# GpSimd adds the two gated projections in VectorE's place, and the orders of steps are made anew

### What does this kernel compute?

```python
D_MODEL, BATCH, SEQ, DEPTH = 1024, 8, 4096, 1
...
h = rmsnorm(x, norm_g[l])
proj = jnp.einsum('bsd,de->bse', h, w_in[l])
q, k, v, z_a, u_b, v_b, z_b, g_a, g_b = jnp.split(proj, pts, axis=-1)
y_a = stick_breaking_attention(q, k, v) * jax.nn.silu(z_a)
y_b = spatial_gating(jax.nn.gelu(u_b), jax.nn.gelu(v_b),
                     sgu_ln_g[l], sgu_ln_b[l], w_spatial[l], b_spatial[l]) * jax.nn.silu(z_b)
p_a = jnp.einsum('bse,ed->bsd', y_a, w_up_a[l])
p_b = jnp.einsum('bse,ed->bsd', y_b, w_up_b[l])
merged = jax.nn.sigmoid(g_a) * p_a + jax.nn.sigmoid(g_b) * p_b
x = x + jnp.einsum('bsd,de->bse', merged, w_out[l])
...
return rmsnorm(x, final_norm_g)
```

### What does the change do?

The sum of the two gated products is made by GpSimd, with the same operands and the same output. It stands on GpSimd's queue between the powers of the layer norm and those of the output's norm of the same tile. Every wait for the semaphore `v_m` becomes one for `g_m`. VectorE's stream "rest" has one step less for each sum, and the four tables of steps are other tables (the same steps of each stream in another merging; the streams themselves keep their own order). The set of banks that VectorE empties early is not changed.

```diff
 PE_ORDER = unpacked(
-    "44f2a4f2a18f2a8f2a8f2a3f2a4f2a12f2a4f2a4f2a4f2a5f2a8f2a2faoa4f2a3fo2a3fo2a4fo2a4f2a4f2a4f2a5f2a8f2a"
+    "44f2a2f2a20f2a7f2a9f2a3f2a4f2a12f2a4f2a4f2a4f2a5f2a8f2a2faoa3f2a3fo2a4fo2a4fo2a4f2a4f2a4f2a5f2a8f2a"
...
 DVE_ORDER = unpacked(
-    "6re3rer4e5re2r7er2e7r2e3p3e2rererp3ereprep2eperpr2e2p3e2r2pe2rp2e2p3eperpr2ep2erxeryx2e2xey2pepy2rpy"
+    "6re3rer4e3re2rer2er6e6reperprep3e2reprer2e2p3e2reperpr2e2p3erprpeprere2p3eperpr2ep2erxeryxexexye2pep"
...
@@ pe_fill
                     if m == 0 and c in (0, 6, 7):
-                        e.wait_ge(v_m, 8 * t + (6, 7, 8)[(0, 6, 7).index(c)])
+                        e.wait_ge(g_m, 8 * t + (6, 7, 8)[(0, 6, 7).index(c)])
@@ act_empties, and dve_empty for "u" and "v"
-                    e.wait_ge(v_m, 8 * t)
+                    e.wait_ge(g_m, 8 * t)
@@ dve_rest
-            elif kind == "pa" and m > 0:
-                yield from dve_add(e, t, m - 1)
-            elif kind == "pb" and m == 7:
-                yield from dve_add(e, t, 7)
@@ dve_empty
             if m >= 2:
-                e.wait_ge(v_m, 8 * a + m - 1)
+                e.wait_ge(g_m, 8 * a + m - 1)
             e.tensor_tensor(out=tm[(2 * m + h) % 4], in0=bank(*x), in1=gate(g), op=ALU.mult).then_inc(v_f, 1)
@@
-    def dve_add(e, t, oc):
-        emptied(e, "pa", t, oc)
-        emptied(e, "pb", t, oc)
-        e.tensor_tensor(out=mT3[:, oc, :], in0=tm[(2 * oc) % 4], in1=tm[(2 * oc + 1) % 4], op=ALU.add).then_inc(v_m, 1)
-        yield 1
@@ pool_main
             for b in (0, 2):
                 e.wait_ge(v_ln, NLN * t + LN["vr", b])
                 e.tensor_tensor(out=c_vr(b, 2), in0=c_vr(b, 2), in1=nh, op=ALU.pow).then_inc(g_vr, 1)
+            for oc in range(8):
+                pool_add(e, t, oc)
             for b in range(4):
                 blk = 4 * t + b
...
+    def pool_add(e, t, oc):
+        emptied(e, "pa", t, oc)
+        emptied(e, "pb", t, oc)
+        e.tensor_tensor(out=mT3[:, oc, :], in0=tm[(2 * oc) % 4], in1=tm[(2 * oc + 1) % 4], op=ALU.add).then_inc(g_m, 1)
```

More of the change, by code:

```diff
@@ L35 @@
 PE_ORDER = unpacked(
-    "44f2a4f2a18f2a8f2a8f2a3f2a4f2a12f2a4f2a4f2a4f2a5f2a8f2a2faoa4f2a3fo2a3fo2a4fo2a4f2a4f2a4f2a5f2a8f2a"
[L37 to L49, removed]
-ACT_ORDER = unpacked(
[L51 to L60, removed]
@@ L61 @@
-DVE_ORDER = unpacked(
-    "6re3rer4e5re2r7er2e7r2e3p3e2rererp3ereprep2eperpr2e2p3e2r2pe2rp2e2p3eperpr2ep2erxeryx2e2xey2pepy2rpy"
[L63 to L76, removed]
@@ new lines @@
+    "44f2a2f2a20f2a7f2a9f2a3f2a4f2a12f2a4f2a4f2a4f2a5f2a8f2a2faoa3f2a3fo2a4fo2a4fo2a4f2a4f2a4f2a5f2a8f2a"
+    "2faoa3f2a3fo2a2f2o2a6f2a3f2a2f2a2f2a6f3ao2aoa2o4f2a4f2a3f2afa2fa3f2a6f2a3f2a4f3o2a3f2a3f2a4f2a2f2a7f"
+    "2a3f2afo2faofafaoa2f2a2f2a2f2a9f2a3f2a4f2o2a2fo2a4f2a2f2a2f2a3f2a6fafa2f2a4f3o2a3f2a3f2a3f2a2f2a2f2a"
+    "3f2a6f2a3f2afo2f2ao2fo2a3fo2a3f2a2f2a2f2a4f2a6f2a2f2a2of2a3f2o2a3f2af5a2fafa2faf2a2f2a5f3o2a3fo2a3f"
+    "2a3f2a2f2a2f2a6f2a2f2afo2fo2a3f2o2a3f2a2f2a4f2a3f2a5fo2a3f2o2a2f2a3f2a5f2a2faoa2f2aoa2f2a5f2a5f3a2fa"
@@ new lines @@
+    "2o2f2a2fo6a5f2a2fa2fo2a3fo2a3f2a3f2a5f4aof2o2a3f2a2f2a2f2a4f3a2f2o2a3f2a3f2a2f2a4f2a3f2a5fo2a3f2o2a"
+    "2f2a3f2a5f2a2faoafafo2a3f2a4f2af2a6f4ao2fo2a2fo4a3f2a2f2a3fa2f2a2fo2a3fo2a3fo2a3f2a3f2a5f4aof2o2a3f"
+    "2a4f2a2f2a2f2a4f2afa3fo2a3f2o2a4f2a4f2a2f2af2a2f2a4f2o2a3fo2a3f2a5f2a4f2a2f2a2fao3fo2afo6a2f2a3f2a2f"
+    "2a5f2o2a3fo2a3f2a2f2a2f2a5fa2f2a3f2o2a3fo2a3f2a3f2a3f2afafa4f2a3f2a4fo2a3f2o2a2f3afa3f2a3f2a5f2a2fao"
+    "3f2afoao2ao2a2f4a3faf2a2f2ao3f2afo2ao4a3f2a2f2a6faf2a2fo2a3f3o2a3f2a3f2a3f2a3f2a6f4ao2fo2a3fo2a3f2a"
@@ new lines @@
+    "2f2af2a2f2a6fa2f2a5f2o2afo2aoafa3f2a3f2a5f2a5f2af2a2o2a2fo2a4f2a3f2a2f2a3f2a3f2a3fa2f2a4f2o2a3f2o2a"
+    "3f2a3f2a3f2a3f2a3f2a4f4ao3f2o2a3fo2a3f2a2f2a3f2a3f2a3f2a6f3a6f2o2a2f2o2a2f2a2f2a6f2a3f2afafaf2af2af"
+    "2o2f2a2f2o6a3f2a2f2a7f2a4fa2f2a5fo2f3o2a3f2a3f2a3f2a3f2a3f2a3f2a3fafa2f2a4f2o2a3f2o2a3f2a3f7afa4fa3f"
+    "2ao2fo2ao2ao2a2f2a8f3a2fa4f2a4f4ao3f2ao5fo2ao10f2a6fa4f4o32f")
+ACT_ORDER = unpacked(
+    "2re2re2r5erer6er2aeraea4er2e2ar4e2aere2araeae2a3er2a2e2ar2e2a2eaearae3ar4ae2ae4aer2a2e2a2er2a2e2a2ea"
+    "earae3ar4ae2ae5aereae2a2e4ar10ae2r2er3aeae3aer7ae2areaeae2ae2ara2ra2e2aear3aeae2are10aere3a2e2areaea"
+    "e2aeae3ae5ae4ae5a2e4ae2ae2ae2ae4ae4aeaea2e2ar2ear2e3a3r2a3re2a2e2rerae3ae2ar2er2ae2aer2ae2rae13aeae"
+    "3a2e4a2e4ae6ar2e4a2e8ar3ar3ar2ar2e2ar2e3a3ea3ra2e3a2r3eaeae2rareareae4aear2ere2ae2are10ae2ae2ae2ae6a"
+    "er4ae2ae6a2e4a2e8ar3ar3ar2ar2e2ar2e3a3ea3ra2e3a2r3e2a2ea2rear2aere4ar2ar3er2ae2ae10ae2ar2ae2ae2ae2ae"
+    "6a2e5are3ae2ae6ar3ar2ar3a2e4ar2ar3e2a2er2ae2r2are3reae2raera2erae3aeaerere4aer13aeae2ae2ae2ae3ar3a2e"
+    "2ae2ae2ae2ae8ar3ar3ar2a2e3a2ra2ea2r2a3re2aeae2rea2eae2r5ar4aer2e5ae2ar3er4ae2ar8ae2ae2ae2ae2ae2ar2ae"
+    "2ae6a2e4a2e9ar2ar2ar3a2e2ar2a2er2a2rare2ra2r3eae3ar2aere2r2aeaeaeaera2er2ae2ae2ar6a2e2ae2ae2ae2ae3ar"
+    "ar2ae6ae2ae2ae6ar2ar3ar2a2e2a2r2eae2ar2e2a2r2e2a3e2ra2ea3r3a2r2e5ae2ar2ere2ae2ae10a2e4aer2a2e2a2e4a"
+    "2e4arar8arar2ar4a2e7ar2aera2ra2e5a2e2r2a3e2ra2eae3rar3e3ar3ear5arer4a2e2a5e2ae2a4e4r")
@@ new lines @@
+DVE_ORDER = unpacked(
+    "6re3rer4e3re2rer2er6e6reperprep3e2reprer2e2p3e2reperpr2e2p3erprpeprere2p3eperpr2ep2erxeryxexexye2pep"
+    "y2rpy2pe2rp2e2p3eperpr2ep2erxerxe2x2ey3peyr3pe2pep2rep3xyxerey2rereprpe3peperper2e2pep2exr2x2pype2pe"
+    "pe4rpere2pereprex2e2xepr2eyrpe3pe4pe2rp2exrxerx2epey3pe2pe3p2epepep2exexexepy4pe2pepepe2pepepep3exex"
+    "e2xpr3pryr3pe3r2pe3r2p4re3rp4re5rprp3r2xer2x2rp2ey3rp3rp2rp2rp2rprp4er2p3rpe2pe2p3xexe4pyp2e3pepe2pe"
+    "p2e2x2e2x3pypep2epe2pepererexe2xeprp2r2p2erpr2p3rprx3rx3rpyp4re3rperprp3rp4reprprp4r2xe2rx3rp2rp2rp"
+    "2rp2rprp4er2p3rexex2pepepy3p2e2p2e3xe5pepe2pe2xe2py2pep2epe2pepererexe2xeprp2r2p2erpr2p3rprx3rx3r2py"
+    "e4rp3reprprp3rp4r2eprprp3rp4rxre2r2x2rp2rp2rpr2p3erprep2rpepepx3e2x3pepey5p2e2pe3xe4pep2e4p2ep2ex2e"
+    "2xpereypreprperpr2pr2pr2p2e2x3rxp4repe3rprp7rperprp7reprp6rp2rxer2x2rep2ry2rp2rpr2p2er2p2e2rprpepxep"
+    "2xepe5p2e3p3epxexex3pepype2pep3e3pe2p2erxere2xeprp2r3p2r2e4pe3rp3rerp3rprxe3r3x3repyrprp3rp4rper2prp"
+    "3rp2rpr2prpxre2r2x2rep2rp2rprp3erpre2rpepe5p2e4xpepy2pe2pep2e4pepepe3xe5p3e2pepe3p2erpere2re4xpr2ey"
+    "2r3pe3rpe4r2p3r2p4re3rprprp2rp2xerx4rperprp3rp2rp3rep2rp2rp4rprp5ep4rpepepxexe2xpepype5p2epepep2e4p"
+    "2e4x3p2e2p2e2pepepe2rpeprere2prp2r2e4xp3r2py4rp3r2pre3rp3r2eprprp3rp4rpe2rp3rp2rp2r2xer2x2rp2rp2rp2r"
+    "pr2p3erep3r2p2e3p2e2p2exe3xp2epy2pepe3p2e2pepep3e2pepexex2e2xpr2e2r3p2r3prpr3p2e2peprx2r3x4rpy3rprep"
+    "6reprprp3rp4re2prprp3rp2rpe3re2rep2rp4rxrx3e2xpre3r7p4xy19e2r2ere3r2e2r")
@@ L77 @@
 SP_ORDER = unpacked(
-    "15fq5f3q4f2z2f2z8fq4d9fq4fq4f4d3fq6fq5fy2fz2fy2fzyz4dqyz6fq7fyfz3f2dyzq3fy3fzf2dqyfz9f2dqyz6f2dqyfz"
-    "10f2dqyz4f2dyfzq11f2dfyqz9f2dyqz5f2dyqfz2fdyz2fq2d2fdyfz2fq3f2dfdyz5fq2d3fdyz2f2dq2fdyz6f2dqfdyz5f2d"
-    "q3fdyz4f2d3fq3fdyfz5f2dq2fdyfz3f2dfq6fdyzf2dfq5fdyz5f2dfq6fdyzf2dfq7fdyz4f2d7fdy6f2d4fdy8f2d6fdy11f")
+    "15fq5f3q7f2zf2z9fq4d6fq2fq9f4dq6fq5fy2fzfy3fzyz4dqyz6fq9fy2f2dzyzq2fy2f2dfzy2fzq10f2dyqz11f2dq2fyfz"
+    "6f2dqfyz11f2dyzq10f2dqyfz5f2dyqz3f2dyfqz3fdy3fzfq2f2dfdyz5fq2d3fdyz2f2dq2fdyz4fq2f2dfdyz6f2dq3fdyz2f"
@@ L81 @@
+    "2dq4fdyz4f2dq5fdyfz2f2dq3fdyfz6f2dqfdyfz4f2dfq2fdyfz3f2dfq5fdyz2f2d4fq3fdyfz4f2d6fdy5f2d5fdy5f2d4fdy"
+    "16f")
 BY_VECTOR = (
@@ L234, in build_nc @@
     a_za, a_sx = sem("a_za"), sem("a_sx")
-    v_yb, v_m, v_os, a_os, g_or, v_fin = sem("v_yb"), sem("v_m"), sem("v_os"), sem("a_os"), sem("g_or"), sem("v_fin")
+    v_yb, g_m, v_os, a_os, g_or, v_fin = sem("v_yb"), sem("g_m"), sem("v_os"), sem("a_os"), sem("g_or"), sem("v_fin")
     def c_ss(blk):
@@ L1225, in dve_empty @@
             if a > 0 and j >= 4:
-                e.wait_ge(v_m, 8 * a)
+                e.wait_ge(g_m, 8 * a)
             e.tensor_copy(out=xbuf(j), in_=bank(*x)).then_inc(v_f, 1)
```

### What does the profiler show before the change?

One profiled execution on the slowest core, in us unless ns is written; L12 is line 12 of the kernel. 1 busy time (PEld: TensorE's weight loads), 2 busy tenths in 40 slices (PEclk: granted clock), 3 DMA queues, 4 the chain that ended last, 5 costly groups with the idle time before them and its releaser, 6 DMA issues.

```text
span 1635.7 us, 26473 instructions; the slowest of 8 cores (1622.3 to 1635.7 us)
## 1 busy us (share of the span) xinstructions
PE 1418.8 (87%) x7287; PEld 564.4 (35%) x7287; DVE 1200.3 (73%) x1676; ACT 1143.2 (70%) x1420; POOL 157.9 (10%) x164
## 2 busy tenths in 40 slices
PE   2659998989899889889989888998998899899787
PEld 1324343334333333333333333333333333333233
DVE  2324566767669967886797698789779879878965
ACT  2224777878779777976895687688579668768951
POOL 2101111011001001100110010011011001101101
PEclk9779999989999999999999999999999999899998
DMA  9697776556634225333534334443354344336332
GB/s 189 183 151 140 160 160 135 122 102 139 131 100 171 85 97 196 135 96 109 198 120 124 137 133 162 148 181 104 108 204 155 107 153 152 117 125 226 142 135 91
DMA packets 123806, 229.87 MB, mean 141 GB/s; under 512 B 49808, under 2 KB 88080, under 8 KB 116496
## 3 DMA queue, kind: packets, MB, share of 16 engines
q1 hardware_dynamic: 80448, 195.66, 36.8%
q0 software_dynamic: 43216, 32.51, 12.4%
HBM read 202.05 MB, written 53.35 MB: 156 GB/s over the span
## 4 chain that ended last, share of the span: by engine, by line
PE 60%; ACT 12%; DVE 9%; issue 9%; DMA 8%; POOL 1%; DVEq 0%; ACTq 0%; SPq 0%; POOLq 0%
PE ps L726 11%; PE ps L681 8%; PE lp L787 8%; PE ps L819 7%; PE ps L759 6%; PE ps L749 5%; DVE ring L1361 4%; ACT ring L1010 4%; PE ps L719 4%; PE lp L791 3%; PE ps L684 3%; PE ps L713 2%; ACT L L1020 2%; DMA U<-x 2%; PE lp L801 2%
## 5 line engine op out<-in xcount | busy, mean ns | idle before, releaser
L1010 ACT ACTIVATE ring<-lp 128x1024 f16<-128x1024 f32 x576 | 563.4, 1028 | 191.1 <-PE lp L787 149.2
L1353 DVE TENSOR_TENSOR ring<-ring 128x1024 f16<-128x1024 f16 x500 | 341.9, 686 | 111.6 <-ACT ring L1010 104.2
L1361 DVE TENSOR_TENSOR ring<-ring,X 128x4096 f16<-128x4096 f16 x144 | 324.3, 2285 | 49.8 <-ACT X L1026 49.7
L726 PE MATMUL ps<-U 128*128 128x512 bf16 x1024 | 249.0, 390 | 7.1 <-DVE U L1095 4.0
L787 PE MATMUL lp<-q,kT 64*128 64x512 bf16 x1152 | 214.8, 414 | 30.3 <-ACT ring L1010 17.9
L681 PE MATMUL ps<-U 128*128 128x512 bf16 x768 | 183.4, 390 | 19.7 <-ACT kT L858 17.4
L819 PE MATMUL ps<-ring,dvb 128*64 128x512 f16 x1152 | 152.9, 396 | 32.1 <-DVE ring L1361 31.6
L726 PEld LDWEIGHTS ps<-U 128*128 128x128 bf16 x1024 | 96.5, 100 | 145.8 <-issue 48.1
L749 PE MATMUL ps<-U 128*128 128x512 bf16 x512 | 129.7, 395 | 8.9 <-DVE U L1276 4.7
L787 PEld LDWEIGHTS lp<-q,kT 64*128 64x128 bf16 x1152 | 68.1, 138 | 197.3 <-issue 195.7
L719 PE MATMUL ps<-U 128*128 128x512 bf16 x512 | 124.2, 388 | 4.9 <-ACT U L882 4.2
(11 more groups left out here) (102 smaller groups left out, 1501.6 us busy)
## 6 DMA issues: line engine op xcount, KB each, us to landing
U<-w_s SPq DMA_DIRECT2D x64, 768.0 KB, 4.8
U<-w_s SPq DMA_DIRECT2D x42, 1024.0 KB, 6.2
U<-x SPq DMA_DIRECT2D x60, 512.0 KB, 6.3
out<-U POOLq DMA_DIRECT2D x32, 512.0 KB, 3.5
hT_s<-U SPq DMA_DIRECT2D x8, 1024.0 KB, 8.0
U<-hT_s SPq DMA_DIRECT2D x8, 1024.0 KB, 8.1
dvb<-dv_s SPq DMA_DIRECT2D x20, 256.0 KB, 3.6
dvb<-dv_s SPq DMA_DIRECT2D x36, 128.0 KB, 3.5
```

Source lines behind the costliest of these rows:

```text
L726: ins = e.matmul(ps, lhsT=w[:, o + c * 128:o + (c + 1) * 128], rhs=hT3[:, c, :], start=(c == 0), stop=(c == 7))
L1010: e.activation(out=ring[:, k % NRING, :], in_=ZP[TICK["z", k] % 2], func=AF.Sigmoid, scale=-0.125).then_inc(a_sig, 1)
L1353: e.tensor_tensor(out=ring[:, k % NRING, :], in0=ring[:, (k - 1) % NRING, :], in1=ring[:, k % NRING, :], op=ALU.mult).then_inc(v_pr, 1)
L1361: e.tensor_tensor(out=ring[:, k:k + 4, :], in0=ring[:, k:k + 4, :], in1=Xb[s % 4].unsqueeze(1).to_broadcast([128, 4, 1024]), op=ALU.mult). ...
```

### What were the times without the change?

| | us |
|---|---|
| median of 3 runs (lowest to highest) | 1636.43 (1635.35 to 1637.06) |
| profiled execution, its own time | 1637.29 |
| its span, slowest core | 1635.7 |
| span of the eight cores | 1622.3 to 1635.7 |
| TensorE busy | 1418.8 (87%) |
| VectorE busy | 1200.3 (73%) |
| ScalarE busy | 1143.2 (70%) |
| GpSimd busy | 157.9 (10%) |

### Did it help?

The edit saved 1.1% of the run time.

| | before | after |
|---|---|---|
| median, us | 1636.68 (1635.35 to 1637.06, 4 runs) | 1617.35 (1614.76 to 1625.5, 4 runs) |
| ratio of the times, 95% interval | | 0.9891 (0.986 to 0.9921) |
| profiled execution, its own time | 1637.29 | 1625.5 |
| spans of the eight cores | 1622.3 to 1635.7 | 1601.4 to 1623.8 |

The kernel became 1.1% faster; 1637 us had been predicted, with a range of 1625 to 1649. In some executions one die or both run visibly slower, whatever the kernel; every time and ratio in this document leaves those out.

What follows compares the result with a forecast made beforehand. The prediction took TensorE to set the pace where the change acts, with VectorE following closely. Its terms summed as 1636.4 - 2.5 + 1.5 + 1.5, about 1637 us, with a range of 1625 to 1649.

Steps and rivals of the forecast that it cites:

- a quarter of the 27 us freed on VectorE: The faster side: shorter TensorE waits for scaled weights and emptied banks, giving 1629 us; chance of faster 0.36.
- -2.5, +1.5 and +1.5 us: Terms added to 1636.4 us: VectorE time freed, last addition later on GpSimd, both engines hindering each other in SBUF.
- waits for the scaled weights: TensorE's waits on VectorE in the attention, 31.6 us in all, named the largest on VectorE that touch TensorE.
- The 27 us taken off VectorE: 64 additions of about 0.42 us leave VectorE; its chain share, 9 parts in 100, gains 2 to 3 us.
- Hindrance between the engines: VectorE and GpSimd both reading SBUF, with VectorE's large products filling much of its time: 1 to 2 us lost.
- A sum that meets nothing: A 128x512 addition on GpSimd, estimated at 1.2 us, 75 us in all, well within GpSimd's idle time.
- The later last sum: Before the output projection: last addition 0.8 us later, up to 6 us over eight tiles, mostly hidden, 1.5 us lost.
- The move by itself: Moving the additions from VectorE to GpSimd, all terms together: forecast at +0.5 us.

### Why was the prediction wrong?

**The main cause.** The kernel became faster through the new tables of steps, and not through the move of the sums. With the new tables and the sums left on VectorE it took 0.9834 of the time before (0.9814 to 0.9855), 27 us less; with the old tables and the sums on GpSimd 1.002 (1.0004 to 1.0036), 3 us more; with both, as the change has it, 0.9891. The move costs about 9 us of what the tables bring (by the intervals of the two ratios, 3 to 15). And of the tables it is the first 1214 us that count: with new tables there and old ones behind, and the sums on VectorE, the ratio was 0.9835; with the halves exchanged the times were 1635.4 and 1640.5 us, beside a median of 1634.9 for the kernel before.

**The step that failed: the tables had no term.** The prediction took the new orders as a servant of the move. They were to hide a latency, or to turn a quarter of the 27 us freed on VectorE into shorter waits of TensorE for scaled weights and emptied banks, and that was its only way to a faster kernel (1629 us; the terms give 1629.6). The sum had -2.5, +1.5 and +1.5 us, all for the move, and none for four tables rewritten over nearly their whole length. Measured, that missing term is -27 us. The profile before had room for it: TensorE, which does the same work in either order, stood idle for about 90 of the 890 us between its 1196th and its 5336th matmul, and for 73 of the 301 us before them (core 3). Its waits for the scaled weights, which the prediction named as the largest on VectorE, stayed: 31.6 us before and 32.5 after. The ones that fell were others, above all those for ScalarE's logarithms (37.6 us before, 21.0 after), and no term looked at them. With the new orders alone that stretch of 890 us fell to 874.6 us on the same core, of which TensorE's idle time is 12.6 (90.7 to 78.0) and its busy time 2.7. Over the whole span, in means over the six cores of each kernel with complete records, 13.4 of 22.7 us lie in the busy time of the same matmuls, with a mean granted clock of 0.958 before and 0.965 with the new orders. The mean clock doesn't explain the gain: new tables for the first part alone gained as much at a mean of 0.961, and the halves exchanged gained nothing at 0.962.

TensorE's two waits, for ScalarE's logarithms before and after, and for the scaled weights after (pages):

```profile
L801 PE MATMUL lp<-L,cstb 128*128 128x512 f16 x272 | 78.3, 412 | 38.2 <-ACT L L1020 37.6
L801 PE MATMUL lp<-L,cstb 128*128 128x512 f16 x272 | 76.4, 407 | 21.5 <-ACT L L1020 21.0
L819 PE MATMUL ps<-ring,dvb 128*64 128x512 f16 x1152 | 151.6, 393 | 33.6 <-DVE ring L1351 32.5
```

**The 27 us taken off VectorE: right in length, wrong in value.** 64 sums of 0.42 us were gone, and VectorE's busy time didn't fall (1200.3 and 1201.1 us), since its products that read two operands from SBUF grew by 25 us. Of the gain of 2.5 us put down for them, nothing is to be seen in the times.

**Hindrance between the engines: the mechanism was right, the size wasn't.** 1 to 2 us had been set. With GpSimd's sums cut to 16 of 512 columns and all waits kept, the kernel with the new tables went from 0.9891 to 0.9834 of the time before, so the full sums cost about 9 us, and VectorE's ring products were back at 688 ns in place of 727. In the trace after, 69 of the 500 ring products and 14 of the 144 scalings overlap a sum, and they alone hold the 25 us. A sum that meets nothing takes 1.15 us, as estimated from the one larger row of GpSimd (1.2); but the mean is 1.61, since many wait for VectorE, and VectorE for them. The timeline of the kernel after (its slowest core) has a scaling of 2.28 us on VectorE, a sum on GpSimd and a scaling behind it (VectorE's two scalings take 5.44 us together and not 4.5; the sum 3.07):

```profile
572.13 5.44 DVE L1351 TENSOR_TENSOR ring<-ring,X 128x4096 f16<-128x4096 f16 x2
572.36 3.07 POOL L1437 TENSOR_TENSOR U<-U 128x512 bf16<-128x512 f16 x1 [7.17 <-DVE U L1242]
```

A product of 0.69 us that begins while a sum runs takes 1.33:

```profile
582.97 1.15 POOL L1437 TENSOR_TENSOR U<-U 128x512 bf16<-128x512 f16 x1 [7.55 <-DVE U L1242]
...
583.34 1.33 DVE L1343 TENSOR_TENSOR ring<-ring 128x1024 f16<-128x1024 f16 x1
```

And at the end of the last tile, where VectorE's products take one operand from PSUM, neither waits for the other:

```profile
1595.22 1.15 POOL L1437 TENSOR_TENSOR U<-U 128x512 bf16<-128x512 f16 x1 [0.93 <-DVE U L1242]
1595.76 0.69 DVE L1242 TENSOR_TENSOR U<-ps,ring 128x512 f16<-128x512 f32 x1
...
1596.59 1.15 POOL L1437 TENSOR_TENSOR U<-U 128x512 bf16<-128x512 f16 x1 [0.23 <-DVE U L1242]
1596.62 0.69 DVE L1242 TENSOR_TENSOR U<-ps,ring 128x512 f16<-128x512 f32 x1 [0.17 <-PE ps L749]
```

The Trainium skill, "SBUF — State Buffer", section "Who interferes with whom", has this as a rule: a VectorE instruction with two SBUF inputs contends with a GpSimd instruction that reads SBUF, one with at most one such input does not (outside VectorE's 2-port modes), the shared port pair is an exclusive lock, and the order of issue decides who is blocked. By that rule the trace agrees in all three places: 5.44 us for two scalings, 1.33 for a product, and 0.69 for one that reads PSUM. Had I gone through VectorE's rows with it, the 666 us of ring work (products and scalings, both operands in SBUF) would have stood out as the largest part that a sum can hit.

**The later last sum: the mechanism was right, the size wasn't.** 0.8 us later per tile was forecast, most of it hidden, 1.5 us lost. The trace after shows TensorE waiting 6.1 us for GpSimd's sums, in six waits, against 0.2 us before; so less was hidden than I thought, and it can be part of the 9 us. In the last tile it was 0.86 us, where the kernel before had 0.17:

```profile
1599.62 8.59 PE L759 MATMUL ps<-U 128*128 128x512 bf16 x39 [0.86 <-POOL U L1437]
```

With 16 columns there was one such wait, of 0.8 us. How the 9 us divide between this wait and VectorE's longer products was not tried.

**The move by itself** was forecast at +0.5 us and measured at about +3 with the old tables and +9 with the new. The forecast of the change as a whole failed by leaving out a term, and was off by less in those that it had.

**What stays open** is which of the differences in the first 1214 us of the tables carries the gain. On one core 8.5 us of it are there by TensorE's 355th matmul, done at 131 us before and at 122 us after. Two marks of the new order are in the traces: TensorE's idle time ahead of the carries, the matmuls that add up the attention's logarithms, fell from 38.3 to 21.8 us (mean over cores, new orders alone), and ahead of the spatial mixing from 10 to 2. But six of the carry waits, made zero by moving projection matmuls ahead of them in TensorE's table alone, made the kernel 2% slower (1.0199), and in that run ScalarE's exponentials waited 42.2 us for carries in place of 15.9. No part of the new order smaller than all four tables up to 1214 us has been shown to gain anything.

### What carries over to other kernels?

When a change comes with a new schedule, give the schedule a term of its own, sized by the idle time of the engine that sets the pace (here part of the gain came on top of it, in that engine's busy time), and ask for the two traces at points of equal work: what is gained before the change first acts can't be its doing. The order in which static streams are merged on four engines can be worth more than an operation that moves, and one engine's order edited alone can cost as much: here 27 us won by the one and 32 lost by the other. Before work goes from VectorE to GpSimd, count the time of VectorE's instructions that read both operands from SBUF: it is there, and not in the PSUM readers, that the two engines shut each other out.

### What was not expected of the hardware?

- The lengthening is no slower stream but a wait: products that met a sum took up to 1.65 us for 0.69, scalings up to 3.24 for 2.28, and one sum 5.87 us for 1.15, while a product and two scalings ran one behind the other. The PSUM readers stayed at 0.69 us throughout, also the 22 that overlap a sum.
- After a wait of TensorE of 3.3 us the granted clock, 1.00 before it, had a mean of 0.62 in a stretch of 4 us that began 0.8 us after it, some 3 us of them at 1.2 GHz, and eight matmuls took 2.77 us in place of the 1.90 that eight of the same line take at 2.4 GHz. The kernel before, core 7, in its timeline and by stretch:

```profile
1242.20 2.31 PE L801 MATMUL lp<-L,cstb 128*128 128x512 f16 x6 [3.27 <-ACT L L1020]
1244.30 2.77 PE L719 MATMUL ps<-U 128*128 128x512 bf16 x8
```

```profile
1243.00:1247.00 4.00, 4.00 (x13) 1.35 (x12) 3.20 (x4) 3.80 (x6) 0.00 (x0) 0.62 0.00 2
```
